# Identity products on TensorE in four waits of a two-layer diffusion transformer

**Trace summary.** How to read it: one execution, slowest core, us unless ns; L and a number is a source line. 1 busy time by engine, 2 the same in 40 slices (tenths; PEclk the granted TensorE clock), 3 DMA queues, 4 the chain that set the end, 5 groups by cost and what they waited for, 6 DMA issues and landing times. The chain is left out here.

```text
span 2344.1 us, 38947 instructions
## 1 busy us (share of the span) xinstructions
PE 2150.0 (92%) x16226; PEld 1633.5 (70%) x16226; DVE 1497.9 (64%) x2822; ACT 539.1 (23%) x1187; POOL 248.8 (11%) x335
## 2 busy tenths in 40 slices
PE   5999989969997999999989989897888799999998
PEld 3566655558886755555558889785454588888998
DVE  4534856567775666665665656674676756778754
ACT  3103732431213421111110012111451032111111
POOL 2000100037760000000000111000210000000000
PEclk8999989989999999999999999998898899999999
DMA  8450002100004112122217678332000213323454
GB/s 311 146 196 19 1 19 54 36 2 4 4 4 145 37 53 55 54 54 67 59 56 245 219 221 247 112 90 68 1 1 19 72 37 90 86 80 87 141 167 143
DMA packets 235633, 205.09 MB, mean 87 GB/s; under 512 B 6771, under 2 KB 219458, under 8 KB 235266
## 3 DMA queue, kind: packets, MB, share of 16 engines
q1 hardware_dynamic: 222050, 157.07, 22.6%
q0 software_dynamic: 12416, 42.32, 5.4%
q10 hardware_dynamic: 992, 3.21, 0.4%
HBM read 200.48 MB, written 2.10 MB: 86 GB/s over the span
## 5 line engine op out<-in xcount | busy, mean ns | idle before, releaser
L1599 PE MATMUL banks<-mem 128*128 128x384 f32 (+1 forms) x2296 | 622.1, 433 | 0.0
L1599 PEld LDWEIGHTS banks<-mem 128*128 128x128 f32 x2296 | 434.4, 189 | 187.2
L2453 PE MATMUL banks<-mem 128*128 128x128 f32 x2464 | 285.5, 277 | 18.1 <-PEq L1938 7.7
L2453 PEld LDWEIGHTS banks<-mem 128*128 128x128 f32 x2464 | 279.3, 192 | 29.5 <-issue 23.5
L2013 PE MATMUL banks<-mem 128*128 128x256 f32 (+1 forms) x672 | 180.0, 424 | 9.4 <-ACT mem L3385 5.1
L2013 PEld LDWEIGHTS banks<-mem 128*128 128x128 f32 x672 | 128.4, 193 | 60.7 <-issue 21.3
L1860 DVE TENSOR_TENSOR mem<-mem,banks 128x384 f32<-128x384 f32 (+1 forms) x287 | 131.1, 487 | 39.4 <-PE banks L1599 36.7
L694 PE MATMUL banks<-mem 128*128 128x384 f32 x448 | 146.4, 485 | 2.1 <-PEq L440 1.4
L996 PE MATMUL banks<-mem 64*64 64x64 f32 x3840 | 127.7, 220 | 18.5 <-DVE mem L1272 11.4
L996 PEld LDWEIGHTS banks<-mem 64*64 64x64 f32 x3840 | 120.1, 136 | 28.7 <-DVE mem L1272 13.7
L1524 PE MATMUL banks<-mem 128*128 128x256 f32 x560 | 127.2, 388 | 11.0 <-PEq L1388 8.8
(11 more groups left out here) (401 smaller groups left out, 2964.9 us busy)
## 6 DMA issues: line engine op xcount, KB each, us to landing
mem<-in_ffn_w_up SPq DMA_DIRECT2D x88, 512.0 KB, 5.1
mem<-in_w_mod POOLq DMA_DIRECT2D x48, 512.0 KB, 5.0
mem<-in_w_mod POOLq DMA_DIRECT2D x16, 1024.0 KB, 7.3
mem<-in_ffn_w_down SPq DMA_DIRECT2D x32, 512.0 KB, 4.7
mem<-in_ab_w_in SPq DMA_DIRECT2D x24, 512.0 KB, 5.2
mem<-in_ffn_w_down SPq DMA_DIRECT2D x16, 768.0 KB, 6.1
mem<-in_ffn_w_down SPq DMA_DIRECT2D x16, 704.0 KB, 6.6
mem<-in_ffn_w_down SPq DMA_DIRECT2D x16, 640.0 KB, 5.4
```

The lines of the kernel that those rows point to most:

```text
L1599: last = nc.tensor.matmul(fast.out(i, name), weights[:, k, :], tokens[:, k, :], start=k == 0, stop=k == 3)
L2453: last = c.nc.tensor.matmul(self.out(name), rows(k), weights[:, k - lo, :], start=k == 0, stop=k == 10)
```

**Timings so far.**

| what | value |
|---|---|
| time before, median of 3 (lowest, highest) | 2348.28 us (2337.39, 2351.69) |
| the profiled execution: its time, its span | 2345.86 us, 2344.1 us |
| TensorE (PE) busy, share of the span | 92% |
| VectorE (DVE) busy, share of the span | 64% |
| mean granted clock of TensorE | 0.966 |
| granted clock 36 to 50 us, 50 to 52, 52 to 54 us | 0.50, 0.60, 1.00 |
| granted clock 292 to 310 us, 310 to 312, 312 to 314 us | 0.50, 0.75, 1.00 |
| granted clock 496 to 512 us, 512 to 514, 514 to 516 us | 0.50, 0.90, 1.00 |
| granted clock 728 to 736 us, 736 to 738, 738 to 740 us | 0.50, 0.58, 1.00 |
| starts of the last four modulation products in front of L2176 (16 records each) | 29.82, 32.37, 34.90, 37.56 us |
| first product on the modulated tokens (L2013) | 48.41 us |
| end of the attention units, first transpose behind them (L512) | 302.74, 306.53 us |
| end of VectorE's work in the chunk products, first row sum of the delta rule (L992) | 496.72, 499.23 us |
| end of VectorE's work in the gated norm, first mixing product (L1524) | 731.48, 731.94 us |

**Computes.**

```python
mx = (sc @ w_mod[l] + b_mod[l]).reshape(b, 1, N_MOD, d)          # modulation from the condition
hx = modulate(rmsnorm(x, norm_g[l, 0]), mx[:, :, 0], mx[:, :, 1])
px = split_cols(hx @ w_in, AB_SPLITS)                            # the same for z
...
obx = diff_attention_blocks(dq_x, ...)                           # softmax(s0) - lam * softmax(s1), times v
oax, _ = gdn_bidir(qx, kx, vx, gx, bx, s_ctx)                    # gated delta rule in chunks of 64, two directions
out_x = concat([gdn_out(oax, px[1], gdn_g), diff_out(obx, diff_g, lam_init)]) @ w_out
...
def gdn_out(o, gate, norm_g):
    return rmsnorm(o, norm_g) * silu(gate)
```

**Patch.** Two helpers multiply the identity by a part of the constant table (512 columns) or by itself (128 columns) into a bank of PSUM that nothing else uses at that point. They are called on TensorE's list at these places, with the counts given.

```diff
+def spin(c, bank, n):
+
+    for _ in range(n):
+        c.nc.tensor.matmul(c.ps[:, bank, :], c.tab["ident"], c.table[:, 0:512], start=True, stop=True)
+
+
+def spin_short(c, bank, n):
+
+    for _ in range(n):
+        c.nc.tensor.matmul(c.ps[:, bank, 0:128], c.tab["ident"], c.tab["ident"], start=True, stop=True)
...
 def diff_attention(c):
...
             def turn_unit(u):
 
 
+                if u >= n_long:
+                    spin(c, 0, 1)
                 pe.wait_ge(weighed, u + 1)
...
                 if 0 <= i - 1 < n_units:
                     turn_unit(i - 1)
 
+            spin(c, 0, 8)
             for h in range(4):
                 pe.wait_ge(normed, h + 1)
...
 def chunk_products(c):
...
                 last.then_inc(multiplied, 1)
+            pe.wait_ge(dve_drained, groups - 1)
+            spin(c, 0, 9)
...
 def delta_rule(c):
...
+            spin(c, OUT, 4)
             for b in range(-2, STEPS // 2):
                 now, ahead, later = pair(b), pair(b + 1), pair(b + 2)
+                if b == -1:
+                    spin(c, OUT, 8)
                 if now:
                     read_state(now[0])
...
                 if later:
                     row_sum(later[0])
+                if b == -2:
+                    spin(c, OUT, 2)
                 if now:
                     read_state(now[1])
...
 def gdn_output(c):
...
                                  start=True, stop=True).then_inc(summed, 1)
+            pe.wait_ge(logged, 1)
+            spin(c, 0, 16)
...
 def first_block(c):
...
                 m.product(n, c.slot(mod_lo + n, 2, D), 6 + n // 4).then_inc(mod_product, 1)
+                if n >= 3:
+                    spin_short(c, 4, 11 if n + 1 < n_first else 18)
             pe.wait_ge(columns, 4)
             pe.wait_ge(mod_drained, 2)
             spread.turn_columns(0, (4, 5, 6, 7))
             pe.wait_ge(spread.columns, 4)
+            spin_short(c, 4, 38)
             pe.wait_ge(act_modulated, ACT_PARTS)
             pe.wait_ge(dve_modulated, KT - ACT_PARTS)
```

**After the run.** Run time went up by 0.89%.

The kernel with the change takes 2370.12 us in the median of 8 runs (2359.86 to 2378.5), beside 2349.35 us of the kernel before (8 runs, 2337.39 to 2356.53): a ratio of 1.0089, 95% interval 1.0072 to 1.0107. The profiled execution took 2374.61 us with a span of 2372.8 us, 28.7 us more than the span of before. That is more than the 20.8 us between the medians; the experiments come back to it.

What follows compares the result with a forecast made beforehand. TensorE was taken as the busy engine in most of the kernel, idle at the four changed places. Terms +2.5, +5, +5 and 0 gave +12.5 us on 2348.3; 2359 us was taken, range 2340 to 2371 us.

Steps and rivals of the forecast that it cites:

- The price of a product: At all four places: a 512-column f32 product leaves two records and takes 0.86 us, a 128-column one 0.215 us.
- Gated norm: Sixteen products of 13.8 us end 5 us late; the next stage regains 2.6 us from the clock; net +2.5 us.
- Chunk products to delta rule: Products ahead of row sums and squares: squares 7 us late, 2 us back from the clock; +5 us.
- First modulation: Last product about 4 us later, 38 short ones take 8.2 us in a 5.1 us wait; +5 us after credits.
- a later wait for weights: After the first block's modulation products: perhaps 2 us given back, beside 1.6 us from the clock.
- Attention's tail: Behind the attention units: eight products last 6.9 us in a 3.8 us gap; faster transposes pay for it, 0.
- The sum: All four changed places together: +12.5 us on 2348.3 us, with 2359 us taken as the forecast.
- the case in which a product costs half: At all four places: one record per product, so all fit their gaps; about 8 us gained, 2340 us.
- The strongest way to the other side: Not slower if products take half the time: all fit their gaps, about 8 us gained, 2340 us.

**Why the prediction was right in its direction and too small.**

The forecast was slower, by 10.7 us (2359 us), because the added products last longer than the waits that they fill. The kernel became slower by 20.8 us (ratio 1.0089), and the main cause, for 15.2 of the 20.8 us, is that one: with the same products in the same places at half the price, by 256 columns for 512 and half as many short ones, the kernel took 2340.79 us, 0.9958 of the time before, while the granted clock stayed at 1.00 at the places in the traces of both. The added products keep the clock up, and what of them outlasts the wait delays the work behind it by as much; everywhere but in attention's tail the full clock gives only a part of that back.

- *The price of a product*, 0.86 us for 512 float32 columns, read from the start of one such product to the start of what followed it. It held: sixteen of them lasted 14.0 us. Such a product leaves two records in the trace (32 for the sixteen, some 0.43 us apart); whoever takes one record for one product has half the price, and by that price every count of the change would have fitted its gap. The Trainium skill has the two factors of it: "FP8 and Floating Point Precision", section "TensorE Precision Notes", has a true float32 product make four passes through the array, and "TensorE: Matmul & The Clock Gate", section "Back-to-back issue gap", gives N / 2.4 + 2.5 ns at full clock for a single product of N columns by itself. With that for each pass, an estimate from both is 4 x 215.8 = 863 ns, and the trace agrees with its 0.86 us. The short ones, of 128 columns, took 0.23 to 0.24 us for the 0.215 forecast.
- *Gated norm*, forecast +2.5 us (5 us late, 2.6 us back from the clock). Measured +3.7: 6.2 us late at the mixing product, 2.4 back. The products could begin only after the first logarithm, 0.5 us behind TensorE's last work, and VectorE then waited 6.55 us for TensorE at the stage's end.
- *Chunk products to delta rule*, forecast +5 us. Measured +5.8: the squares start 7.35 us late, as forecast (7), and 1.6 us come back through the clock.
- *First modulation*, forecast +5 us: the last modulation product about 4 us late, then 38 short products of 8.2 us in a wait of 5.1, less what the clock and a later wait give back. Measured +7.2 between the first trace of before and the first of the change, and +8.4 in the mean of all their traces, the largest miss at a place. The last modulation product started 5.9 us late: one such product with its eleven short ones takes 3.63 us, not 3.4, and before the change the first of four such products began only 1.3 us after the one ahead of it, not the 2.5 us that the forecast took for all. The eighteen short products behind it, which the forecast left out, added 1.4 us, and the 38 added 3.2. So the first projection is 10.5 us late, 1.65 us come back while it runs at full clock, and about as much where a later half-clock stretch (75 to 79 us before) is gone. The 2 us that I credited to a later wait for weights were not there: that wait was 2.06 us before and 2.11 us after. With this part alone in the kernel it took 2354.92 us, 5.5 us more than before.
- *Attention's tail*, forecast 0. Measured -2.9 us (-2.7 in the mean of all traces). The eight products cost 2.9 us at the gap behind the last unit, but the units themselves win 4.3 us at full clock and the transposes and what follows 1.5, more than I had set against it.
- *The sum* is the step that failed, in three of its terms. The forecast's own terms gave +12.5 us, and I took 10.7, leaning towards the case in which a product costs half, though the rows were clear on its price. The places measured 15.2 us in the mean of three traces of before and two of the change; the first modulation was 3.4 us above its term and attention's tail 2.7 below, so that their sum missed by 2.7 only is in part luck. The largest miss is a term put at nothing without a reason: the rest of the kernel, which I took for unchanged, holds the other 5.6 us of the 20.8. Taken apart: 10.7 forecast, 1.8 taken off the sum without a row, 2.7 at the places, 5.6 behind them. The part behind the places scatters by 8.1 us between traces of the kernel before and by 13.4 us between two traces of the change, so single traces can't settle it. But by an estimate from the span and mean granted clock of all runs it spent 107 us at half clock in the change and 93 in the kernel before, worth some 4 to 5 us, and with products at half the price 107 too. So the 5.6 us are likely a further price of the change; what causes it stays open.
- *The strongest way to the other side*, products at half the price that all fit and a time of 2340 us, was right as a condition: at that price the kernel took 2340.79 us.

**What to carry to other kernels.**

Work that only keeps the clock up has to end before the wait does, or the work behind it starts late. Price it from start to start of a like product of the same type, not by one record, and size it so that the releaser still comes last: here the same idea cost 0.9% at one length and gained 0.4% at half of it. At the end of a stage that all engines leave together, filler on one engine holds up all of them. And before explaining a difference in stages that a change doesn't touch, trace the same kernel twice and compare the granted clock of all its runs.

**What the runs showed of the hardware.**

How long the clock stays low behind a wait differs from run to run of one kernel: in the 60 us of layer 1's attention its mean was 0.60 in one trace of the change and 0.80 in the next, and the part of the kernel that holds this stretch took 1545.7 and 1532.3 us. The Trainium skill says in "TensorE: Matmul & The Clock Gate", section "What's actually happening", that the point where the clock changes varies between runs, because the monitor doesn't restart with a kernel. These runs agree that it varies, here by 13.4 us or over half a per cent between two traces of one kernel; the reason no run here tests.

The clock came back while TensorE did nothing but transposes. Between 304 and 306 us of before TensorE did nothing, and from 306.53 to 311.56 it did nothing but the transposes behind the attention units; the clock rose during them. Stretches of 2 us of before, and the timeline's row of the same work:

```profile
304.00:306.00 2.00, 0.00 (x0) 0.00 (x0) 1.68 (x3) 0.68 (x2) 0.00 (x0) 0.50 0.00 0
308.00:310.00 2.00, 2.00 (x11) 1.82 (x10) 1.08 (x2) 1.52 (x2) 0.00 (x0) 0.50 0.00 0
310.00:312.00 2.00, 1.56 (x10) 1.18 (x8) 0.00 (x0) 1.58 (x3) 0.00 (x0) 0.75 0.00 0
312.00:314.00 2.00, 1.05 (x4) 0.68 (x5) 1.10 (x2) 0.50 (x1) 0.00 (x0) 1.00 0.00 0
```

```profile
306.53 5.03 PE L512 MATMUL banks<-mem 128*128 128x128 f32 x24 [3.78 <-DVE mem L606]
```

The other two traces of before show the same: transposes from 305.0 and 305.1 us on, a clock of 0.50 in 306 to 308, and 0.59 and 0.63 in 308 to 310 us, with nothing else on TensorE since the units ended 3.8 us before the first of them. The Trainium skill says in "TensorE: Matmul & The Clock Gate", section "Part 4: PE-mode transpose", that the full clock doesn't engage for transposes; here a stretch with nothing else on TensorE went from 0.50 to 1.00, so for the float32 transposes of this kernel the measurement decides against it.
